# Latents: one block gathered and three by dense products, half of the prompt's gathers moved into the product loop, gate cells evacuated by two engines

### What is the reference?

```python
def _peer(h, w_q, sub_keys, u_tab, v_tab):          # h: tokens x 1024; u_tab, v_tab: 16384 x 1024
    q = (hf @ w_q).reshape(T, 8, 2, 128)
    s = jnp.einsum('thpd,hpkd->thpk', q, sub_keys)  # 8 heads, 2 halves, 128 keys
    v1, i1 = lax.top_k(s[:, :, 0], 16)
    v2, i2 = lax.top_k(s[:, :, 1], 16)
    cand = (v1[..., :, None] + v2[..., None, :]).reshape(T, 8, 256)
    cidx = (i1[..., :, None] * 128 + i2[..., None, :]).reshape(T, 8, 256)
    top_s, pos = lax.top_k(cand, 16)
    idx = jnp.take_along_axis(cidx, pos, axis=-1).reshape(T, 128)
    gates = jax.nn.softmax(top_s, axis=-1).reshape(T, 128)
    ...
        u = jnp.take(u_tab, ib, axis=0)
        a = jax.nn.gelu(jnp.einsum('td,tkd->tk', xb, u))
        ve = jnp.take(v_tab, ib, axis=0)
        return jnp.einsum('tk,tkd->td', gb * a, ve)
```

### What does the change do?

Dense blocks go from two to three (ND), gathered latent blocks from two to one (NG). The prompt's first 64 expert rows are gathered in the routing stage (XROWS), in nine steps, and the other 64 in the product loop, ahead of the 128 of the gathered latent block. The cell stage stands by itself after the routing steps, with 96 groups of four tokens instead of 64; VectorE evacuates the even groups and ScalarE the odd ones. The loop goes by single keys (128) instead of pairs, since three blocks of sums take six banks. The latents' routing works on six or four (head, block) rows at a time.

```diff
-NG = 2
-ND = 2
-ROWS = NG * P
+NG = 1
+ND = 3
+XROWS = 64
+XSTEPS = XROWS // 8
+ROWS = P - XROWS + P
...
+NCELL = ND * P // 4
...
         def row_place(n):
...
+            return (0, XROWS + n) if n < P - XROWS else (1, n - (P - XROWS))
...
+        def row_share(n):
+
+            return (ROWS + TOPK) * n // NKEYS
+
+        DENSE_ROWS = [(row_share(n), row_share(n + 1)) for n in range(NKEYS)]
...
+            sp.wait_ge(s["pu_used"], XROWS)
+            sp.wait_ge(s["pv_used"], XROWS)
+            load_utile(0)
+            load_vtile(0)
             for c in range(NCHUNK):
...
+            for g in range(NCELL):
+                hot_scaled(g)
+                if g and g % 2 == 0:
+                    cells_out(g - 1)
+            cells_out(NCELL - 1)
...
+            for n in range(NKEYS):
+                act.wait_ge(s["pre_filled"], n + 1)
+                if n >= 3:
+                    act.wait_ge(s["act_ready"], n - 2)
+                A.activation(glu[n % 3].rearrange("p c t -> p (c t)"), bank[6 + n % 2][:, 0:ND * P], ACT.Gelu_apprx_tanh).then_inc(
...
-                link(V.tensor_tensor(oh, pos.unsqueeze(2).to_broadcast([P, 64, TOPK]),
-                                     iota16.unsqueeze(1).to_broadcast([P, 64, TOPK]), ALU.is_equal))
+                link(V.tensor_tensor(oh, pos.unsqueeze(2).to_broadcast([P, 16 * R["q"], TOPK]),
+                                     iota16.unsqueeze(1).to_broadcast([P, 16 * R["q"], TOPK]), ALU.is_equal))
...
-            for st in range(STEPS):
-                slices, cells = step_slices(st), list(step_cells(st))
...
+            for st in range(XSTEPS + 1):
+                slices = step_slices(st)
...
+            for st in range(XSTEPS + 1, 10):
+                for j, k in step_slices(st):
+                    dense_slice(j, k)
+            dve.wait_ge(s["exp_done"], 1)
+            normalize(route_d, GATED.rearrange("p b (h k) -> p b h k", h=PH), 1)
+            dve.wait_ge(s["psum_ready"], 2 * XSTEPS)
+            dve.wait_ge(s["key_ready"], 3)
+            def cells_out(g):
+
+                c, at = divmod(g, TCHUNK // 4)
+                dve.wait_ge(s["cell_filled"], 4 * (g + 1))
+                if c >= 2 and at == 0:
+                    dve.wait_ge(stage_stored[c % 2], 16 * (c // 2))
+                V.tensor_copy(stage[c % 2][:, :, 4 * at:4 * at + 4], bank[4 + g % 4][:, :].rearrange("p (t i) -> p i t", t=4)).then_inc(
+                    s["stage_even"], 1)
+
+            for g in range(NCELL):
+                hot_group(g)
+                if g >= 2 and g % 2 == 0:
+                    cells_out(g - 2)
+            cells_out(NCELL - 2)
...
-            for p in range(NPAIR):
-                r = p // (GSPAN // 2)
...
+            for n in range(NKEYS):
+                r, p = n // GSPAN, n // 2
+                dve.wait_ge(s["glu_ready"], n + 1)
...
+                V.tensor_tensor(act_w[n % 2].rearrange("p (c t) -> p c t", c=NCHUNK), glu[n % 3], gtile[r % 2][:, n % GSPAN, :, :],
                                 ALU.mult).then_inc(s["act_ready"], 1)
...
+                row_work(*DENSE_ROWS[n])
...
+            for g in range(NCELL):
+                cell_group(g)
...
+            def before_gelu(n):
+
+                p, a = n // 2, n % 2
+                if a == 0:
+                    pe.wait_ge(utile_full[p % 3], 16 * (p // 3 + 1))
+                if n >= 2:
+                    pe.wait_ge(s["glu_ready"], n - 1)
+                for k in range(KD):
+                    ins = MM(bank[6 + n % 2][:, 0:ND * P], utile[(p + 2) % 3][:, a, k, :], h2T[:, k, 1 + NG:NB, :],
+                             start=(k == 0), stop=(k == KD - 1))
                 ins.then_inc(s["pre_filled"], 1)
...
+            for n in range(NKEYS):
+                p, a = n // 2, n % 2
+                if n + 2 < NKEYS:
+                    before_gelu(n + 2)
+                pe.wait_ge(s["act_ready"], n + 1)
+                if a == 0:
+                    pe.wait_ge(vtile_full[p % 3], 16 * (p // 3 + 1))
+                for b in range(ND):
+                    for j in range(2):
+                        ins = MM(bank[2 * b + j][:, :], act_w[n % 2][:, b * P:(b + 1) * P],
+                                 vtile[(p + 2) % 3][:, a, j * 512:(j + 1) * 512], start=(n == 0), stop=(n == NKEYS - 1))
                 ins.then_inc(s["v_used"], 1)
```

More of the change, by code:

```diff
@@ L52 @@
 GSPAN = 8
-STEPS = NKEYS // 8 + 1
-CELL_STEP = 10
-EXPERT_PAIR = (3, 9, 14, 19)
+EXPERT_PAIR = (3, 9)
+NCELL = ND * P // 4
 PROMPT_PAIR = 50
@@ L272, in build_trunk_layer @@
         qTl = [seg(TA, D + i * NLAT, NLAT) for i in range(2)]
[L273 to L287, removed]
+        sc = [seg(DA, i * 1536, 1536, "p (b h a n) -> p b h a n", b=ND, h=2, a=2) for i in range(2)]
@@ new lines, in build_trunk_layer, with route_tiles, quads @@
+        scg = seg(XF, 0, 2 * D, "p (j h a n) -> p j h a n", j=2, h=4, a=2)
+        def route_tiles(area, lo, onehot, cand, q):
+            at, taken = {}, lo
+            for name, n in (("topv", 32), ("topi", 32), ("topif", 32), ("pairv", 16), ("pairp", 16), ("posa", 16), ("posb", 16),
+                            ("posaf", 16), ("posbf", 16), ("sel0", 16), ("sel1", 16)):
+                at[name] = seg(area, taken, n * q)
+                taken += n * q
+            def quads(x):
+                return x.rearrange("p (q a k) -> p q a k", q=q, a=2)
+            return dict(q=q, topv=quads(at["topv"]), topi=quads(at["topi"]).bitcast(U32), topif=quads(at["topif"]),
+                        pairv=at["pairv"].rearrange("p (q k) -> p q k", q=q), pairp=at["pairp"].bitcast(U32),
+                        posa=at["posa"].bitcast(U32), posb=at["posb"].bitcast(U32), posaf=at["posaf"], posbf=at["posbf"],
+                        sel=[at["sel0"], at["sel1"]], gsum=seg(area, taken, 32), grec=seg(area, taken + 32, 32),
+                        onehot=onehot, cand=cand.rearrange("p (q i j) -> p q i j", q=q, i=16))
@@ L295, in build_trunk_layer @@
+        route_g = route_tiles(HA, 4 * D, seg(XF, 4096, D), seg(DA, 2 * D, D), 4)
         pdots = seg(TA, 5568, P)
@@ L302, in build_trunk_layer @@
         IDX = seg(RA, 13056, NG * P, "p (b n) -> p b n", b=NG).bitcast(U32)
[L303 to L306, removed]
+        GATED = seg(RA, 13184, ND * P, "p (b n) -> p b n", b=ND)
+        GATEG = seg(RA, 13568, NG * P, "p (b n) -> p b n", b=NG)
+        rowtile = [seg(RA, i * D, D) for i in range(9)] + [seg(RA, 14080, D)]
+        urow, vrow = rowtile[0::2], rowtile[1::2]
         utile = [seg(W, 4096 * i, 2 * D, "p (a k e) -> p a k e", a=2, k=KD) for i in range(3)]
@@ L309, in build_trunk_layer @@
         stage = [seg(W, 4096 * i, 4096, "p (i t) -> p i t", t=TCHUNK) for i in range(2)]
[L310 to L313, removed]
+        gtile = [seg(area, 3 * D, 3 * D, "p (c i t) -> p i c t", c=NCHUNK, i=GSPAN) for area in (DA, TA)]
+        glu = [seg(HA, 2 * D + ND * P * i, ND * P, "p (c t) -> p c t", c=NCHUNK) for i in range(3)]
+        act_w = [seg(HA, 3200 + ND * P * i, ND * P) for i in range(2)]
         hot1 = [seg(HA, 3 * D + 4 * P * i, 4 * P, "p (t n) -> p t n", t=4) for i in range(2)]
         hot2 = [seg(HA, 4 * D + 4 * P * i, 4 * P, "p (t n) -> p t n", t=4) for i in range(2)]
-        keyT = [seg(TA, D + 256 * i, ND * P) for i in range(3)]
+        keyT = [seg(TA, D + ND * P * i, ND * P) for i in range(3)]
         moe = seg(TA, 0, NB * D, "p (b d) -> p b d", b=NB)
@@ L446, in step_heads @@
             return range(2 * s, 2 * s + 2) if s < NQ // 2 else ()
[L448 to L452, removed]
         def step_slices(s):
@@ L700, in _ @@
             g.wait_ge(s["prompt_topk"], 1)
-            for i in range(NQ + 1):
-                if i == NQ // 2:
-                    g.wait_ge(s["prompt_topk"], 2)
+            for i in range(XSTEPS + 1):
                 for k in range(PSTEP):
-                    if i < NQ:
+                    if i < XSTEPS:
                         n = i * PSTEP + k
@@ L720, in _ @@
                                              ).then_inc(pv_full[n % PSLOTS], 16)
+            g.wait_ge(s["prompt_topk"], 2)
+            g.wait_ge(s["pu_used"], XROWS)
+            g.wait_ge(s["s_read"], NQ)
             for what, n in row_steps(0, ROWS + TOPK):
                 rows = urow if what == "dot" else vrow
-                if what == "dot" and n % (2 * TOPK * 2) == 0:
-                    g.wait_ge(s["topk_done"], 5 + n // (4 * TOPK))
+                b, at = row_place(n)
+                if what == "dot" and b == 1 and at % (4 * TOPK) == 0:
+                    g.wait_ge(s["topk_done"], 5 + at // (4 * TOPK))
                 if n >= RSLOTS:
                     g.wait_ge(s["urow_used"] if what == "dot" else s["vrow_used"], n - RSLOTS + 1)
-                b, at = row_place(n)
+                numbers = IDXP[:, at // TOPK, at % TOPK:at % TOPK + 1] if b == 0 else IDX[:, 0, at:at + 1]
                 g.indirect_dma_start(out=rows[n % RSLOTS], out_offset=None, in_=io["peer_u" if what == "dot" else "peer_v"],
```

(192 more changed lines are left out.)

62 lines of the change are left out of this document (27 added, 35 removed).

### Where does the old version spend its time?

The page is one execution under the profiler, slowest core; times in us unless marked ns, Lnnn a source line. Parts: engine busy times, 40 slices in busy tenths (PEclk is TensorE's granted clock), DMA queues, the critical chain, the costliest instruction groups (busy, mean ns, idle before and its releaser), DMA issues.

```text
span 2367.6 us, 19474 instructions
## 1 busy us (share of the span) xinstructions
PE 1987.9 (84%) x6686; PEld 1156.1 (49%) x6686; DVE 1488.5 (63%) x2945; ACT 363.4 (15%) x889; POOL 889.6 (38%) x816
## 2 busy tenths in 40 slices
PE   4999898667887999868899999988886787877884
PEld 2445654223743444335556666555554454545552
DVE  1322523664157588987765788866775677776778
ACT  3101222101112121136660000000000000000000
POOL 1000000001002656665620245664564566655653
PEclk7999998889898999988899999999998898998898
DMA  8345111003615888889976799999999999999995
GB/s 307 111 142 204 67 36 36 0 0 120 221 54 196 319 314 291 295 310 344 356 269 263 279 389 385 359 408 408 408 409 411 408 408 408 410 408 406 404 410 217
DMA packets 193616, 662.48 MB, mean 280 GB/s; under 512 B 16239, under 2 KB 32826, under 8 KB 183856
## 3 DMA queue, kind: packets, MB, share of 16 engines
q0 software_dynamic: 115392, 421.56, 47.1%
q1 hardware_dynamic: 78128, 239.69, 26.3%
HBM read 638.59 MB, written 22.59 MB: 279 GB/s over the span
## 4 chain that ended last, share of the span: by engine, by line
PE 30%; DMA 25%; DVE 9%; POOL 7%; issue 4%; ACT 2%; DVEq 0%; SPq 0%; POOLq 0%; ACTq 0%
DMA RA<-in_peer_v,RA 21%; POOL RA L730 6%; PE bank L1970 6%; PE bank L2047 6%; PE bank L2061 5%; PE bank L1688 4%; PE bank L2020 4%; DMA W<-in_peer_ut 2%; DVE RA L1506 2%; DMA RA<-in_peer_u,RA 2%; PE bank L1990 2%; PE bank L1942 1%; DVE TA L1618 1%; DVE W L1506 1%; DVE HA L1554 1%
## 5 line engine op out<-in xcount | busy, mean ns | idle before, releaser
L2061 PE MATMUL bank<-W,HA 128*128 128x512 f32 x1024 | 485.5, 630 | 113.1 <-DVE HA L1647 113.1
L2047 PE MATMUL bank<-RA,W 128*128 128x256 f32 x2048 | 466.5, 387 | 52.7 <-DMA W<-in_peer_ut 52.0
L2047 PEld LDWEIGHTS bank<-RA,W 128*128 128x128 f32 x2048 | 397.3, 195 | 139.4 <-DMA W<-in_peer_ut 65.3
L730 POOL DMA_INDIRECT RA<-in_peer_u,RA x256 | 297.9, 1164 | 342.7 <-DVE sml L1601 232.3
L1618 DVE SCALAR_TENSOR_TENSOR TA<-RA,row_gates,TA 128x1024 f32<-128x1024 f32 x254 | 326.6, 1286 | 141.7 <-DMA RA<-in_peer_v,RA 125.6
L2061 PEld LDWEIGHTS bank<-W,HA 128*128 128x128 f32 x1024 | 204.7, 202 | 361.3 <-issue 234.8
L1601 DVE CUSTOM_DVE_ANT_0 RA<-RA,HA 128x1024 f32<-128x1024 f32 x256 | 312.7, 1224 | 106.4 <-DMA RA<-in_peer_u,RA 105.0
L730 POOL DMA_INDIRECT RA<-in_peer_v,RA x256 | 276.9, 1082 | 199.9 <-DVE TA L1618 145.6
L1688 PE MATMUL bank<-W,HA 128*128 128x512 f32 x320 | 143.1, 603 | 6.7 <-ACT HA L778 5.2
L711 POOL DMA_INDIRECT RA<-in_peer_u,RA x86 | 97.6, 1135 | 56.0 <-DVE TA L1506 30.2
L2020 PE MATMUL bank<-RA,W 128*128 128x512 f32 x240 | 114.0, 592 | 0.0
(11 more groups left out here) (332 smaller groups left out, 2203.2 us busy)
## 6 DMA issues: line engine op xcount, KB each, us to landing
W<-in_peer_ut SPq DMA_DIRECT2D x64, 1024.0 KB, 12.8
W<-in_peer_v SPq DMA_DIRECT2D x64, 1024.0 KB, 9.5
W<-in_w_ada SPq DMA_DIRECT2D x12, 2048.0 KB, 12.9
W<-in_peer_wq SPq DMA_DIRECT2D x8, 2048.0 KB, 12.2
cells<-W SPq DMA_DIRECT2D x8, 2048.0 KB, 10.3
W<-in_w_in SPq DMA_DIRECT2D x7, 2048.0 KB, 8.0
W<-in_w_out SPq DMA_DIRECT2D x4, 2048.0 KB, 8.4
DA<-cells SPq DMA_DIRECT2D x8, 1024.0 KB, 24.5
```

Source lines behind the costliest of these rows:

```text
L730: g.indirect_dma_start(out=rows[n % RSLOTS], out_offset=None, in_=io["peer_u" if what == "dot" else "peer_v"], in_offset=bass.IndirectOffs ...
L2047: ins = MM(ps[:, a * ND * P:(a + 1) * ND * P], utile[(p + 2) % 3][:, a, k, :], h2T[:, k, 1 + NG:NB, :], start=(k == 0), stop=(k == KD - 1))
L2061: ins = MM(bank[2 * b + j][:, :], act_w[p % 2][:, a, b * P:(b + 1) * P], vtile[(p + 2) % 3][:, a, j * 512:(j + 1) * 512], start=(p == 0 an ...
```

### How fast was the old version?

| what | value |
|---|---|
| time before, median of 3 | 2365.95 us (2364.36 to 2369.42) |
| the profiled execution: its time, its span | 2370.1 us, 2367.6 us |
| PE / DVE / ACT / POOL busy | 1987.9 / 1488.5 / 363.4 / 889.6 us |
| first prompt dot (L1506) | 746.9 us |
| first cell product (L1990) | 1037.6 us |
| first product of the loop (L2047) | 1239.3 us |
| last start of L2047 | 2315.9 us |
| moved by DMA | 662.48 MB |

### What happened to the run time?

The edit cost 7.8% of the run time.

The changed kernel takes 2550.43 us (median of 4, 2548.88 to 2553.91), against 2365.15 us for the kernel before beside it: 1.0783 times, 95% interval 1.0763 to 1.0803. It is slower, as forecast, but by 185 us instead of 287, and the range of 2610 to 2710 us did not hold it.

The account below looks back on a forecast made before the run. TensorE was taken to bound the product loop. The 2366 us before, plus 270 for the loop and 17 for the routing and cell stages, with the tail unchanged, gave about 2653 us, range 2610 to 2710.

Parts of the forecast that it names:

- The loop goes from DMA to TensorE: Product loop: TensorE bounds it with 1.5 times the columns, 20.8 us for two keys, 1332 us for the loop.
- The loop grows by about 270 us: Product loop: from about 1077 us before to 1332 us plus 15 us for the start, about 270 us more.
- With the hand-offs I take 2.15 us: Cell stage: each of 96 groups takes 2.15 us, ScalarE's 1.85 us with the hand-offs.
- The cell stage would start near 1050 us: End of routing: VectorE is already full late there, and the cell stage starts near 1050 us, 12 us later.
- The cell stage's 206 us: Cell stage: 96 groups at 2.15 us take 206 us together, as much as the 202 us before.
- The evacuation by two engines in turn: Cell stage: ScalarE evacuates every second time, 0.58 us; VectorE needs 1.38 us and half an evacuation a group.
- The way to a faster time: Product loop: it stays paced by DMA at 880 us, giving 2186 us in all; faster was given 0.02.

### Why the direction was right and the time 103 us too high

The main cause of the slowdown is the third dense block in the product loop. It turned a loop that waited for DMA into one that waits for TensorE alone: 1102 us became 1325 us, +223, of a total of +182 in the profiled spans. With the third block's products left out, and everything else of the change kept, the loop took 943 us and the kernel 2172.55 us (2368.0 us for the kernel before on that chip): the rest of the change shortened the loop by 159 us, and the third block's products added 382. With the 64 prompt rows taken out of the loop again, the loop took 1323 us, so their traffic does not set its length.

The forecast was too high in two of its terms, the loop's growth by 47 us and the cell stage by 52; the small rest is a cell stage that started 2 us earlier and a tail that got 3 us shorter.

- **The loop goes from DMA to TensorE.** The prediction said that 1.5 times the columns at TensorE's undisturbed pace give 20.8 us a pair. Right: 20.6 us, with TensorE busy in all of 800 us at granted clock 1.00. Eight products of 384 columns and six of 512 in 10.29 us are 1.67 ns a column, 4.0 cycles at 2.4 GHz. The Trainium skill ("FP8 and Floating Point Precision", TensorE Precision Notes) counts four passes for a true float32 product; the trace agrees with its 4.0 cycles.
- **"The loop grows by about 270 us."** Wrong by 47 us, in two halves. The length before, 1077 us, was read from the first to the last start of the first product, while the length after was worked out for both products; to the last start of the second product the loop before took 1102 us, 25 more. The length after was put at 1347 us: 15 us for the start on top of a pace read a little too high from 100 us (13.9 us a pair for two blocks). The loop took 1325 us, 22 less: the first products of three keys run while the first gate tile comes, and TensorE then waits 2.3 us for VectorE's multiplication by it, after 0.8 us for a tile of the first table.
- **"With the hand-offs I take 2.15 us" for a group of cells.** This is the step that cost most: 96 such groups were put at 206 us, and 154 were measured, 1.6 us a group. The forecast added up mean durations on ScalarE (four scalings of 0.39 us and half a copy, 1.85 us) and put 0.30 us on top for hand-offs between engines. But instructions in a row overlap on both engines: in the changed kernel eight scalings of 0.39 us take 2.65 us in all, and VectorE's instructions of 0.69 us start 0.60 to 0.61 us apart. And there was next to nothing to add for hand-offs: VectorE is busy 146.3 of 150 us (1050 to 1200 us). The trace of the kernel before had the overlap in it: 54 scalings were busy for 17.2 us, 0.32 us each.
- **The cell stage would start near 1050 us.** Right: 1048.0 us. VectorE is full late in the routing (29.2 of 30 us from 970 to 1000 us), as forecast.
- **The cell stage's 206 us, "as much as the 202 us before".** Wrong: it got shorter, and the 202 us before were not the cells' own. That stage also carried the prompt's last rows; without them, and with two engines evacuating, 96 groups take 154 us where 64 took 202. With all prompt rows ahead of the cells the kernel took 2705.37 us, so moving 64 of them into a loop that does not wait for DMA is worth 155 us; without that move, routing and cells would have added 123 us (615.6 against 492.4), where in the changed kernel they save 33.
- **The evacuation by two engines in turn** was counted as half a copy on each, with no gain named for it. With ScalarE alone evacuating, the cell stage took 159 us instead of 154, and the kernel 1.0797 times the time before (1.0771 to 1.0823), not told apart from 1.0783.
- **The way to a faster time** that the prediction named, a loop still paced by DMA at about 880 us, needed TensorE to keep up; such a loop shows only where the third block's products are left out, at 943 us.

### What carries over to other kernels?

Trading traffic for matrix work pays only as long as the bytes are what the loop waits for: work out the engine's undisturbed pace per unit, multiply by the new columns and compare with the bytes' pace, and read both lengths between the same two instructions. Work that uses another resource than the new limit can go into the long loop for nothing, as the 64 prompt rows did: the loop took 1325 us with them and 1323 without, and 155 us were saved ahead of it. For the pace of a full engine take the distance of starts, not the mean duration. Busy time divided by count comes near only within one line: it does not see that a copy starts before the scaling in front of it has ended, and so gave 1.84 us a group for ScalarE alone, where 1.65 was measured. And look for idle time before adding hand-offs: here VectorE was idle for under 4 of 150 us.

### What did the runs show of the hardware?

TensorE ran float32 products without a gap for 800 us at a granted clock of 1.00, beside DMA traffic of 287 to 296 GB/s. On ScalarE, four scalings of 128x128 and one copy of 128x512 came every 1.65 us, though their durations in the changed kernel (0.39 and 0.56 us) add up to 2.1 us. The Trainium skill ("ScalarE: Activation LUTs", What ACT_TABLE_LOAD costs) has activations in a row overlap by about 93 ns. With the copy taken for one more activation, five such overlaps off 2.11 us (4 x 0.387 + 0.563, from the changed kernel) leave an estimated 1.65 us, and the trace with ScalarE evacuating alone agrees in its pace; its records themselves are longer there, 0.49 and 0.66 us in the mean. VectorE's instructions of 512 columns overlapped too: they lasted 0.68 to 0.69 us and started 0.60 to 0.61 us apart.
